# A two-direction mLSTM encoder layer on eight cores: chunk stages of phase 3 reordered, residual scaling moved from GpSimd to ScalarE

### What is the reference?

```python
# mixer A, 4 heads of 256, chunks of 128 positions, once per direction
s = jnp.einsum('bhtd,bhsd->bhts', q, k) * w_intra
num = jnp.einsum('bhts,bhsd->bhtd', s, v) + w_inter[..., None] * jnp.einsum('bhtd,bhde->bhte', q, C)
den = jnp.sum(s, axis=-1) + w_inter * jnp.einsum('bhtd,bhd->bht', q, n)
h = num / jnp.maximum(jnp.abs(den), jnp.exp(-m_t))[..., None]
C_new = decay[..., None, None] * C + jnp.einsum('bhs,bhsd,bhse->bhde', w_s, k, v)
...
hm = (h_fwd + h_bwd).transpose(0, 2, 1, 3)
hm = ((hm - mu) * lax.rsqrt(var + LN_EPS)).reshape(B, S, D_MLSTM) * mh_norm_g
hm = hm * jax.nn.sigmoid(o)
...
mix = jnp.concatenate([hm, hp], axis=-1) @ w_out + b_out      # hp: the pooling mixer
x = layer_norm(DEEPNORM_ALPHA * x + mix, ln1_g, ln1_b)
# then a gated MLP: w_up, a convolution of width 3, silu(gate) * value, w_down
x = layer_norm(DEEPNORM_ALPHA * x + f, ln2_g, ln2_b)
```

### Which lines change?

Phase 3's chunk is cut into stages: `x1` (transposes of the keys, their copy, the scaled keys), `x2` (scores and masks), `u` (state update, all heads, and its cast to bf16), `y` (the products of the four heads down to the statistics) and `z` (normalisation, product with the gate, store). `x1` of chunk r+1 is emitted at the head of chunk r, directly behind its loads, and `x2` of r+1 between `u` and `y` of chunk r. `hf32` and `h32` get a second buffer. In phase 4 the two scalings by alpha of a chunk go from GpSimd to ScalarE.

```diff
@@ buffers @@
-        hf32 = sb("p3_hf32", [128, 1024], F32)
-        h32 = sb("p3_h32", [128, 1024], F32)
+        hf32 = sb("p3_hf32", [128, 2, 1024], F32)
+        h32 = sb("p3_h32", [128, 2, 1024], F32)
@@ the transposes and scaled keys, unchanged inside @@
+        def st_x1(r):
+            j, s, nx = ctx(r)
             for blk in range(8):
                 P.pe(lambda e, blk=blk: e.transpose(
                     out=psTb[:, blk * 128:(blk + 1) * 128], in_=kb[:, s, blk * 128:(blk + 1) * 128],
                     identity=identb[:]),
                     reads=[('kb', s), 'identb'], banks=['T'])
             P.dve(lambda e: e.tensor_copy(out=kT[:, s, :], in_=psTb), banks=['T'], writes=[('kT', s)])
...
@@ scores, unchanged inside @@
+        def st_x2(r):
...
@@ the state update, formerly inside the loop over heads @@
+        def st_u(r):
+            j, s, nx = ctx(r)
+            for h in range(4):
+                for db in range(2):
+                    i8 = 2 * h + db
+                    bk = i8 % 2
+                    P.pe(lambda e, h=h, db=db, bk=bk: e.matmul(
+                        psD[:, bk, 0:257], lhsT=kdf[:, s, h * 256 + db * 128:h * 256 + db * 128 + 128],
+                        rhs=va[:, s, h, :], start=True, stop=True),
+                        reads=[('kdf', s, h), ('va', s)], banks=[('D', bk)])
+                    P.dve(lambda e, h=h, i8=i8, bk=bk: e.scalar_tensor_tensor(
+                        out=Sf[:, i8, :], in0=Sf[:, i8, :], scalar=G[:, j, 16 + h:17 + h], in1=psD[:, bk, 0:257],
+                        op0=ALU.mult, op1=ALU.add),
+                        banks=[('D', bk)], reads=[('Sf', i8), 'G'], writes=[('Sf', i8)])
...
+            P.act(lambda e: e.copy(out=Sfb[:, nx, :, :], in_=Sf[:]), reads=SFK, writes=[('Sfb', nx)])
@@ st_y: products, denominators, h32, statistics of the four heads; st_z: normalisation, hm and its store @@
+        def st_y(r):
...
+        def st_z(r):
...
         load(0)
+        st_x1(0)
+        st_x2(0)
         nconv = 0
-        for j in range(NM):
-            do_chunk(j)
-            want = min(NCONV, ((j + 1) * NCONV + NM - 1) // NM)
+        for r in range(NM):
+            if r + 1 < NM:
+                load(r + 1)
+                st_x1(r + 1)
+            st_init(r)
+            st_u(r)
+            if r + 1 < NM:
+                st_x2(r + 1)
+            st_y(r)
+            st_z(r)
+            want = min(NCONV, ((r + 1) * NCONV + NM - 1) // NM)
             while nconv < want:
                 emit_weight_convert(P, c, nconv)
                 nconv += 1
@@ phase 4, at the head of a chunk and again ahead of the addition of bdn @@
-            P.pool(lambda e: e.tensor_scalar(out=R[:, rs, :], in0=R[:, rs, :], scalar1=ALPHA, scalar2=0.0,
-                                             op0=ALU.mult, op1=ALU.add),
-                   reads=[('R', rs)], writes=[('R', rs)])
+            P.act(lambda e: e.activation(out=R[:, rs, :], in_=R[:, rs, :], func=AF.Copy, scale=ALPHA),
+                  reads=[('R', rs)], writes=[('R', rs)])
```

More of the change, by code:

```diff
@@ L699, in load, with ctx, st_init @@
                   writes=[('sbs', s)])
[L701 to L706, removed]
+        def ctx(r):
+            return M[r], r % 2, (r + 1) % 2
+        def st_init(r):
+            j, s, nx = ctx(r)
             if r == RS:
@@ L711, in do_chunk @@
                       writes=[('Sfb', s)])
-            if _STOP == 5:
-                return
+        def st_x1(r):
+            j, s, nx = ctx(r)
             for blk in range(8):
@@ L719, in do_chunk @@
             P.dve(lambda e: e.tensor_copy(out=kT[:, s, :], in_=psTb), banks=['T'], writes=[('kT', s)])
-            if _STOP == 1:
-                return
             for h in range(4):
@@ L726, in do_chunk @@
                     reads=[('kb', s), 'G'], writes=[('kdf', s, h)])
-            if _STOP == 2:
-                return
+        def st_x2(r):
+            j, s, nx = ctx(r)
             for h in range(4):
@@ L744, in do_chunk @@
                     banks=['Sc'], reads=['G', 'cst'], writes=[('STb', s, h)])
-            if _STOP == 3:
-                return
+        def st_u(r):
+            j, s, nx = ctx(r)
+            for h in range(4):
[10 more added lines that the diff above has]
+                        banks=[('D', bk)], reads=[('Sf', i8), 'G'], writes=[('Sf', i8)])
+            SFK = [('Sf', i) for i in range(8)]
+            if r == RS:
+                P.dve(lambda e: e.tensor_scalar(out=Sf[:], in0=Sf[:], scalar1=flg[:, 0:1], scalar2=None,
+                                                op0=ALU.mult), reads=SFK + ['flg'], writes=SFK)
+            P.act(lambda e: e.copy(out=Sfb[:, nx, :, :], in_=Sf[:]), reads=SFK, writes=[('Sfb', nx)])
+        def st_y(r):
+            j, s, nx = ctx(r)
             for h in range(4):
@@ L779, in do_chunk @@
                 P.act(lambda e, h=h, bf_=bf_: e.activation(
-                    out=hf32[:, h * 256:(h + 1) * 256], in_=psP[:, bf_, 0:256], func=AF.Copy,
+                    out=hf32[:, s, h * 256:(h + 1) * 256], in_=psP[:, bf_, 0:256], func=AF.Copy,
                     scale=rden[:, h, 0:1]),
-                    banks=[('P', bf_)], reads=[('rden', h)], writes=[('hf32', h)])
+                    banks=[('P', bf_)], reads=[('rden', h)], writes=[('hf32', s, h)])
                 P.dve(lambda e, h=h, bb_=bb_: e.scalar_tensor_tensor(
-                    out=h32[:, h * 256:(h + 1) * 256], in0=psP[:, bb_, 0:256], scalar=rden[:, h, 1:2],
@@ L785, in do_chunk @@
[L785 to L797, removed]
-                        op0=ALU.mult, op1=ALU.add),
-                        banks=[('D', bk)], reads=[('Sf', i8), 'G'], writes=[('Sf', i8)])
@@ L800, in do_chunk @@
-            if _STOP == 4:
-                return
+                    out=h32[:, s, h * 256:(h + 1) * 256], in0=psP[:, bb_, 0:256], scalar=rden[:, h, 1:2],
+                    in1=hf32[:, s, h * 256:(h + 1) * 256], op0=ALU.mult, op1=ALU.add),
+                    banks=[('P', bb_)], reads=[('rden', h), ('hf32', s, h)], writes=[('h32', s, h)])
+                P.dve(lambda e, h=h: e.bn_stats(out=stats[:, h, :], in_=h32[:, s, h * 256:(h + 1) * 256]),
+                      reads=[('h32', s, h)], writes=[('stats', h)])
@@ L819, in do_chunk @@
                 P.act(lambda e, h=h: e.activation(
-                    out=hf32[:, h * 256:(h + 1) * 256], in_=h32[:, h * 256:(h + 1) * 256], func=AF.Identity,
+                    out=hf32[:, s, h * 256:(h + 1) * 256], in_=h32[:, s, h * 256:(h + 1) * 256], func=AF.Identity,
                     scale=rstd[:, h:h + 1], bias=nmr[:, h:h + 1]),
-                    reads=[('h32', h), 'rstd', 'nmr'], writes=[('hf32', h)])
-            P.pool(lambda e: e.tensor_tensor(out=hm[:, s, :], in0=hf32[:], in1=so[:, s, :], op=ALU.mult),
-                   reads=[('hf32', h) for h in range(4)] + [('so', s)], writes=[('hm', s)])
+                    reads=[('h32', s, h), 'rstd', 'nmr'], writes=[('hf32', s, h)])
+            P.pool(lambda e: e.tensor_tensor(out=hm[:, s, :], in0=hf32[:, s, :], in1=so[:, s, :], op=ALU.mult),
+                   reads=[('hf32', s, h) for h in range(4)] + [('so', s)], writes=[('hm', s)])
             P.dma('sp', lambda e: e.dma_start(out=c.hm_s[j], in_=hm[:, s, :]), reads=[('hm', s)])
@@ L833, in do_chunk @@
                 c.dbg(P, 'STb', STb[:, s, :, :].rearrange("p a b -> p (a b)"), [128, 512], BF16, [('STb', s, h) for h in H4])
-                c.dbg(P, 'h32', h32[:], [128, 1024], F32, [('h32', h) for h in H4])
-                c.dbg(P, 'hn', hf32[:], [128, 1024], F32, [('hf32', h) for h in H4])
+                c.dbg(P, 'h32', h32[:, s, :], [128, 1024], F32, [('h32', s, h) for h in H4])
+                c.dbg(P, 'hn', hf32[:, s, :], [128, 1024], F32, [('hf32', s, h) for h in H4])
                 c.dbg(P, 'den', den[:].rearrange("p a b -> p (a b)"), [128, 8], F32, [('den', h) for h in H4])
```

### Where does the old version spend its time?

How to read it: one execution, slowest core, us unless ns; L and a number is a source line. 1 busy time by engine, 2 the same in 40 slices (tenths; PEclk the granted TensorE clock), 3 DMA queues, 4 the chain that set the end, 5 groups by cost and what they waited for, 6 DMA issues and landing times. The chain is left out here.

```text
span 10834.3 us, 184905 instructions; the slowest of 8 cores (10807.6 to 10834.3 us)
## 1 busy us (share of the span) xinstructions
PE 8705.0 (80%) x51104; PEld 4792.8 (44%) x51104; DVE 4052.6 (37%) x8442; ACT 2018.2 (19%) x3697; POOL 1994.4 (18%) x1331
## 2 busy tenths in 40 slices
PE   6998899599964433787697979797979797979797
PEld 3443344244432211444355454545454545454545
DVE  2333333211135542555441525151525151516152
ACT  1112211111123320111120303030303030303030
POOL 0000000011112213767510202020202020201021
PEclk9999999899975556889898999898989898989898
DMA  3113321532247896333336464646464646464645
GB/s 66 30 33 78 80 48 32 104 69 66 66 103 154 156 138 142 119 126 120 133 141 226 148 233 153 228 154 228 156 226 156 229 153 226 155 226 156 226 154 201
DMA packets 502739, 1528.14 MB, mean 141 GB/s; under 512 B 153680, under 2 KB 334032, under 8 KB 430160
## 3 DMA queue, kind: packets, MB, share of 16 engines
q1 hardware_dynamic: 313632, 1230.48, 31.5%
q0 software_dynamic: 181888, 263.28, 13.7%
q10 hardware_dynamic: 6192, 22.55, 0.5%
HBM read 1489.05 MB, written 272.59 MB: 163 GB/s over the span
## 5 line engine op out<-in xcount | busy, mean ns | idle before, releaser
L1268 PE MATMUL p_psU<-p_x1t,p_wu 128*128 128x512 bf16 x14080 | 3077.7, 381 | 132.3 <-DVE p_tg L1215 58.7
L1268 PEld LDWEIGHTS p_psU<-p_x1t,p_wu 128*128 128x128 bf16 x14080 | 1374.3, 98 | 1791.1 <-issue 168.4
L1309 PE MATMUL p_psD<-p_wd,p_hT 128*128 128x256 bf16 x14080 | 1620.0, 279 | 620.6 <-DMA p_wd<-wd_t 606.8
L1309 PEld LDWEIGHTS p_psD<-p_wd,p_hT 128*128 128x128 bf16 x14080 | 1400.0, 100 | 840.8 <-issue 648.7
L466 PE MATMUL p_psA<-p_wkv,p_xt 128*128 128x512 bf16 x4992 | 1130.9, 388 | 0.0
L1285 POOL TENSOR_TENSOR p_hT<-p_sg,p_tv 128x512 bf16<-128x512 f32 x440 | 558.9, 1270 | 2499.8 <-PE p_psU L1268 1988.0
L1313 DVE TENSOR_TENSOR p_R<-p_psD,p_R 128x256 f32<-128x256 f32 x320 | 135.9, 425 | 1874.6 <-PE p_psD L1309 1571.0
L466 PEld LDWEIGHTS p_psA<-p_wkv,p_xt 128*128 128x128 bf16 x4992 | 498.7, 101 | 592.6 <-issue 49.6
L1025 PE MATMUL p_psW<-p_wout,p_mixT 128*128 128x512 bf16 x2752 | 686.7, 410 | 7.0 <-DVE p_R L1029 6.3
L609 PE MATMUL p_psO<-p_w,p_xt 128*128 128x512 bf16 x2816 | 609.6, 379 | 0.0
L1212 DVE SCALAR_TENSOR_TENSOR p_tv<-p_psU,p_wc,p_tv 128x511 f32<-128x511 f32 x440 | 329.7, 749 | 695.6 <-ACT p_tv L1209 629.1
(11 more groups left out here) (168 smaller groups left out, 8014.4 us busy)
## 6 DMA issues: line engine op xcount, KB each, us to landing
p_wd<-wd_t SPq DMA_DIRECT2D x160, 2816.0 KB, 11.1
p_wu<-wu_t SPq DMA_DIRECT2D x220, 2048.0 KB, 8.5
p_xt<-xT POOLq DMA_DIRECT2D x148, 512.0 KB, 5.2
wu_t<-w_up POOLq DMA_DIRECT2D x44, 1024.0 KB, 16.6
p_R<-x SPq DMA_DIRECT2D x43, 1024.0 KB, 5.5
x_s<-p_R POOLq DMA_DIRECT2D x43, 1024.0 KB, 4.2
p_R<-x_s SPq DMA_DIRECT2D x40, 1024.0 KB, 6.8
y<-p_R POOLq DMA_DIRECT2D x40, 1024.0 KB, 4.6
```

Of the source, the lines that this page charges most:

```text
L1268: P.pe(lambda e, b=b, kt=kt, gv=gv, pp=pp, s=s: e.matmul(psU[:, b, :], lhsT=wu[:, s, kt, gv, pp * 128:(pp + 1) * 128], rhs=x1t[:, kt, :], ...
L1309: P.pe(lambda e, b=b, blk=blk, m=m, sd=sd: e.matmul(psD[:, b, 0:256], lhsT=hT[:, blk, m * 128:(m + 1) * 128], rhs=wd[:, sd, blk, :], start ...
```

### What were the times without the change?

| what | us |
|---|---|
| two timed runs | 10946.19 and 11603.08, median 11274.63 |
| the profiled execution: time, span of its slowest core | 10835.94, 10834.3 |
| PE, DVE, ACT, POOL busy | 8705.0, 4052.6, 2018.2, 1994.4 |
| phase 3, one chunk, 3150 to 3750 us | 20.0 (30 products hm in 600) |
| phase 3 there, in 200 us: PE, DVE, ACT, POOL busy | 95.42, 117.23, 74.39, 52.52 (from 3500 us) |
| PE clock granted and DMA share there | 0.53 and 0.81 |
| DMA share from 3950 to 4200 us, where the down projection is converted | 0.86 to 1.10 |
| phase 3, mean of one: state update L796, masked score L737 and L741, kT copy L719, cast of the state L806 | 0.471, 0.351, 0.692, 1.904 |
| phase 4, in 200 us: PE, DVE, ACT, POOL busy | 157.92, 118.23, 33.29, 143.04 (from 4700 us) |
| phase 4, mean of one: scaling L964 and L1056, additions L967, L1050 and L1059 | 1.911 and 1.899, about 4.51 |

### What was predicted before the run?

Phase 3 was taken as bound by a dependency loop through all engines, made serial by the exposed key load: +400 us there and -40 in phase 4, net +360 on 10,836 to 10,946, gives 11,250 us, range 11,020 to 11,600.

### What happened to the run time?

Run time went up by 9.5%.

The changed kernel is slower: 11,966.07 us median of 11 runs, against 11,330.95 of 10 runs of the kernel before, which is 1.056. The recorded ratio is 1.0951, with a 95% interval of 1.0803 to 1.11; it is meant for fast runs, in which neither die has a lowered clock, and none of the eleven timed runs of the changed kernel is one. The profiled execution took 11,223.9 us, against 10,835.94, which is 1.036. In each of the eleven timed runs at least one die had a lower granted clock (0.774 to 0.844 as the mean of a core's run, and 0.882 to 0.884 in the profiled execution), so both the ratio of the medians and the recorded one hold more than the change's own stages do. The dies at a clock of 0.882 to 0.884 in those runs took 11,180 to 11,229 us, as the profiled ones did; dies of the kernel before at 0.891 to 0.896 took 10,799 to 10,861.

What follows compares the result with a forecast made beforehand.

Steps and rivals of the forecast that it cites:

- two waits: Phase 3: PE's for the scaled keys, 163.3 us over 33 chunks, and the key transposes' behind the previous chunk's tail, both removed.
- the loop: Phase 3: dependency loop through all engines, no engine full; one turn is a chunk of 19.8 us.
- a worse one: Phase 3: keys of r+1, requested after hm of r-1, are needed at the head of r; 11 us more a chunk.
- sum of seven steps: Phase 3's serial turn from hm's end through key load, transposes, updates, scores, heads and statistics: 33 us, taken as 31.
- a landing on quieter DMA queues: Phase 3: key loads expected to land faster than 7.4 us, the reason for taking 31 us instead of 33.
- the exposed load: Phase 3: the key load, formerly a chunk ahead, no longer hidden; landing put at 7.4 us.
- The last seven chunks: End of phase 3, after the chunks with up-projection conversions: bounded by DMA, said to change little.
- +400: Phase 3: 11 us more for each of the 36 chunks with up-projection conversions.
- -40 us: Phase 4: 1 us saved in each of 43 chunks, as GpSimd sheds 3.8 us but ScalarE's scaling costs about 2.
- the base: Whole kernel before the change: 10,836 to 10,946 us, to which the net of +360 was added.

### Why the direction and the stage costs were right, and the time was not

**The main cause.** The change is slower because the key transposes of the next chunk now stand at the head of a chunk, directly behind the request for those keys, and that request stands in SyncE's queue behind the store of the last output, hm. PE waits 17.6 us a chunk for the keys, and nothing of the chunk overlaps with the next. A turn of phase 3 went from 20.7 to 32.5 us, which is 411.7 us over the 35 chunks between the first and the last up-projection conversion; phase 4 gives some of it back, and the spans differ by 388.1 us net, out of the 635 us between the two medians; the rest is told at the end of this part. With a third buffer for each load and the requests two chunks ahead, and the compute order of the change kept, the turn was 19.1 us and the profiled execution 10,760.32 us instead of 11,223.9. With the kernel before, its order kept and only the loads made late, the turn was 34.7 us.

**Late load against faster order.** The prediction said that the change takes two waits out of the loop, PE's for the scaled keys and the one for the key transposes, and adds a worse one. Both halves are shown: PE's wait for the scaled keys, 4.9 us a chunk before, is gone, and with late loads in both kernels the new order's turn is 2.2 us shorter (32.5 against 34.7); the lateness costs 13.4 to 14.0 us a chunk. An early `load` call in the program is no early request: SyncE waited 27.9 us a chunk for hm, and the requests behind that store went out only then.

**The terms of the turn.** The turn was put at 33 us as a sum of seven steps, and 31 were taken, for a landing on quieter DMA queues. Measured in one turn of 31.84 us, against the forecast: hm's end to the key request 1.8 (2.2), request to transposes 6.3 (7.4), transposes and first copy 1.7 (2), state updates 4.2 (4.5), masked scores 3.5 (3.6), heads 8.1 (8), statistics to hm's end 5.9 (5.5). The quieter DMA that was assumed is there: a key load landed in 6.2 us against 7.4, at a DMA share near 0.5 against 0.8. The turn taken was 1.5 us under the mean of 32.5, and the turn before, put at 19.8 from one chunk, was 0.9 under its mean of 20.7; the two errors nearly cancel, which is luck. The stretch cost +411.7 us on this core, and 404.8 in the mean of eight, where +400 was forecast.

**Which load.** The prediction spoke of the keys as the exposed load. It is the whole block: with the keys alone requested a chunk earlier the turn was 26.3 us, and PE waited 7.4 us a chunk for the queries.

**The last seven chunks.** They were said to be bounded by DMA, which there converts the down projection, and to change little. From the last up-projection conversion to the head of phase 4 it was 279.8 us before and 284.6 after.

**Phase 4.** -40 us was forecast from 1 us a chunk, and -39.3 was measured in the mean of the eight cores (-27.6 to -47.8); on the kernel before, with the two scalings alone on ScalarE, it was -30.2 to -41.4 on four cores. The number was right by luck, as the 1 us was taken and not worked out, and the reason beside it, that the scaling costs about as much on ScalarE and stays in the chain, names no gain. GpSimd even waits longer (140.6 us in 28 chunks for the scaling, and 82.8 us in 27 chunks for its input before). What shortened is on DVE. With the scaling off GpSimd its addition of the bias `bo` begins earlier, on core 2 in the median 2.6 us ahead of the LayerNorm's last statistics instead of 0.5 us behind them, and is over when DVE starts the product with g1. Before, 129 of 344 such products on the eight cores started during an addition of GpSimd, and each ended 2.15 us after that addition had; of the rest none took more than 2.49 us, and most 2.29. After, it was 7 of 344. On core 2 the products took 37.4 us less in all. That this is what the whole phase gained is not shown, as the phase's chain was not followed chunk by chunk. The Trainium skill, "SBUF — State Buffer", section "SBUF: two separate sides", says that GpSimd and a VectorE instruction with two inputs in SBUF take turns on a shared port pair, which the one that starts first holds for its whole instruction. Both traces agree: a product of 2.29 us that starts during an addition ends 2.15 us behind it.

**The step that failed is the base, and the difference of the medians taken as that of the stages.** The prediction added its net of +360 us to 10,836 to 10,946 us, the least disturbed executions of before, and came to 11,250. The net is near the 388 us between the two profiled executions, and 11,250 near the 11,223.9 of the profiled one. The measured time, however, is a median over executions in which dies have a lower granted clock: 11,331 us before, over ten runs, and 11,966 after, over eleven. So the base was 385 to 495 us too low, and the medians differ by 635 us, which is 247 more than the profiled executions do. More than half of the spread had been visible beforehand, as the two times known were 10,946 and 11,603 us. A base of their median, 11,275, would have given 11,635, and the median of all ten, 11,331, would have given 11,691, still 275 under the measured one.

Three other traced runs had one die at a lower clock than the other, and show where such a die loses its time. In the kernel before with the two scalings alone moved, a core at a clock of 0.820 took 708 us more than one at 0.897: 698 of them behind phase 4's last chunk, 10 in phase 4 and 2 in the turns of phase 3. In the changed kernel with the keys alone requested earlier, a core at 0.817 took 606 us more than one at 0.892, 359 of them ahead of phase 3, 215 behind phase 4, 37 in phase 4, and the turns of phase 3 took as long. In the kernel before with its loads made late it was 475 us between a core at 0.817 and one at 0.864, 450 of them behind phase 4, 17 in phase 4 and 2 in the turns of phase 3. The loss lies nearly all in stages that the change does not touch, and the turns that it made longer do not grow with it. Of the recorded ratio of 1.095, 1.036 is shown to come from the changed stages. Whether the change makes dies lose their clock more often or further, or the eleven executions happened to be more disturbed, stays open: no such execution of the two kernels themselves was traced, and six of seven timed runs of the kernel before whose clocks are known had a die at a lower clock too.

### What carries over to other kernels?

When a stage is moved one iteration ahead, move its loads ahead as well, and count that from the place where the request stands in its queue and what the queue waits for, not from where the call stands in the program. The sign before the change is a queue whose own wait ends with the last product of an iteration (488.0 us in 31 chunks here): whatever is requested behind it has only the rest of that iteration to land. Give such a pipeline one more buffer for each load, and look at the DMA share and the landing afterwards: here they went to 1.02 to 1.05 and to 10.0 us, and PE still waited 3.2 us a chunk. And take the base of a forecast from several executions: those of this kernel before, unchanged, lay between 10,838 and 11,970 us.

### What was not expected of the hardware?

A VectorE instruction over one column, `nmr` (the negative mean times the reciprocal deviation) in phase 4, took 3.05 us when it started during an addition of GpSimd. Both on the kernel after, DVE and then POOL in the timeline:

```profile
5218.45 3.05 DVE L1057 SCALAR_TENSOR_TENSOR p_nmr<-p_mv,p_rstd 128x1 f32<-128x1 f32 x1 [1.27 <-ACT p_rstd L1055]
...
5216.96 4.52 POOL L982 TENSOR_TENSOR p_R<-p_R,p_bo 128x2048 f32<-128x2048 f32 x1
```

It ended at 5221.50, 0.02 us after the addition (5221.48); the shortest such instruction of this phase in the trace before took 0.158 us. In the trace before, on core 2, 24 of the 43 started during an addition of GpSimd, and each ended 0.01 to 0.02 us after it. With DMA engines at a share of 1.02 to 1.05 in place of about 0.5, a 256 KB key load took 10.0 us to land instead of 6.2, and a 1,024 KB conversion 22.6 instead of 13.8.
